# Value products in other PSUM banks, an earlier turn of the second token tile, and a last product and store in two parts

## The edit

The first value product of tile 0 in the first layer of the second block goes to bank 0, the second to bank 4, the third to bank 2. The wait for the last expert sums stands ahead of the third product and of those of tile 1. In both layers the turn of tile 1 (into banks 6 and 7) stands ahead of the third product. In the last layer the last product is made in two parts of 256 columns, in two banks; VectorE takes the statistics of the first 512 columns ahead of scaling tile 0, works on each part by itself, and scales tile 1 in two halves, each of which has a store of its own.

```diff
--- before.py
+++ after.py
@@ -262,6 +262,7 @@
     norm_loaded, rg_loaded = sig("norm_gain_and_shift_landed"), sig("gate_matrices_landed")
     mod_summed = sig("modulation_partial_sums_ready")
     mod_cols_in, sums_read = sig("modulation_columns_landed"), sig("expert_sums_read")
+    last_part = sig("last_product_first_part")
     rms_ready, rms_rooted, rms_inverted = sig("mean_square_ready"), sig("mean_square_rooted"), sig("rms_inverse_ready")
     rms_diagonal, rms_turned, h_ready = sig("rms_diagonal_ready"), sig("scaled_x_turned"), sig("layer_input_ready")
     channels_in = sig("channel_parameters_landed")
@@ -2145,7 +2146,6 @@
                     signal, count = read_at_bank[name]
                     pe.wait_ge(signal.sem, count)
             pe.wait_ge(key_scores_read.sem, kr0 + C)
-            pe.wait_ge(sums_read.sem, len(tiles))
 
         x0 = exped.claim(NT)
 
@@ -2787,6 +2787,9 @@
             rqk.append((weights.add([(w, 0, P, KD)], i * 512, 512, 1), qT if i < 3 else kT, i % 3 * 4))
         rc = weights.add([(w, 0, P, KD)], 5120, 416, 1)
         rmz = weights.add([(w, 0, P, KD)], 5536, 512, 2)
+        def value_bank(n, t):
+
+            return psum[:, (0, 4, 2)[n - rv_.first], :] if layer == 0 and t == 0 else bank(n % RING, t)
         x_k = lambda k: xT[:, k, :]
         four = [(0, 0, 0, P), (0, T, P, P), (1, 0, 2 * P, P), (1, T, 3 * P, P)]
         before = keep.pop("stream") if layer == 0 else keep.pop("layer_end")
@@ -2795,20 +2798,27 @@
         def tensor(pe):
             before["tensor"](pe)
             for t in range(NT):
-                if t:
-                    for half in range(2):
-                        rms_turn(pe, j0 + 1, psum[:, 6 + half, :], half).then_inc(rms_turned.sem, 1)
 
                 pe.wait_ge(h_ready.sem, j0 + t + 1)
                 for g in range(rv_.count):
                     n = rv_.first + g
+                    if t == 0 and g == rv_.count - 1:
+                        for half in range(2):
+                            rms_turn(pe, j0 + 1, psum[:, 6 + half, :], half).then_inc(rms_turned.sem, 1)
+                    if t or g == rv_.count - 1:
+
+                        pe.wait_ge(sums_read.sem, DEPTH * NT)
 
                     pe.wait_ge(landed[n % RING].sem, (n // RING + 1) * 32)
 
                     pe.wait_ge(bank_read[n % RING][t].sem, n // RING)
-                    for o, l, r, first, end in half_products(bank(n % RING, t), rv_, n % RING, t, "tokens", x_k, None):
+                    for o, l, r, first, end in half_products(value_bank(n, t), rv_, n % RING, t, "tokens", x_k, None):
                         last = pe.matmul(o, l, r, start=first, stop=end)
                     last.then_inc(half_done[t].sem, 1)
+            if layer == 0:
+                n = rv_.first + rv_.count - 1
+
+                pe.wait_ge(bank_read[n % RING][0].sem, n // RING + 1)
             product(pe, [(rz, "features", x_k, four)])
             for i, (run, dst, first) in enumerate(rqk):
                 if mod:
@@ -2833,7 +2843,11 @@
                 mod.load_bias(act)
             rms_root(act, j0 + 1)
             rms_on_diagonal(act, j0 + 1)
-            read_out(act, 0, rv_, lambda g, b: act.copy(vt[:, 0, at(g, 512)], b))
+            for g in range(rv_.count):
+                n = rv_.first + g
+
+                act.wait_ge(half_done[0].sem, n + 1)
+                act.copy(vt[:, 0, at(g, 512)], value_bank(n, 0)).then_inc(bank_read[n % RING][0].sem, 1)
             load_norms(act)
             read_both(act, rz, lambda g, half, b: act.activation(az[:, 2 * half:2 * half + 2, :], two(b), ACT.Silu))
             for run, dst, first in rqk:
@@ -3045,9 +3059,46 @@
             last.then_inc(half_done[t].sem, 1)
         j1 = (layer + 1) * NT
 
+        def last_product(pe):
+
+            n = ro.first + 1
+            w = weights.view(n % RING, KD, 512)
+            for c in range(2):
+                if c:
+
+                    pe.wait_ge(bank_read[n % RING][1].sem, n // RING)
+                out = bank(n % RING, 1) if c else psum[:, 6, :]
+                for k in range(KD):
+                    last = pe.matmul(out[:, 0:256], mT[:, k, P:T], w[:, k, c * 256:(c + 1) * 256], start=k == 0,
+                                     stop=k == KD - 1)
+                last.then_inc((half_done[1] if c else last_part).sem, 1)
+
+        def last_residual(dve, c):
+            v, n = chains["vector"], ro.first + 1
+            signal, count = (half_done[1], n + 1) if c else (last_part, 1)
+            dve.wait_ge(signal.sem, count)
+            cols = slice(512 + c * 256, 512 + (c + 1) * 256)
+            out = bank(n % RING, 1) if c else psum[:, 6, :]
+            v(dve.tensor_tensor(mg[:, 1, cols], out[:, 0:256], out_gate[:, cols], ALU.mult))
+            v(dve.tensor_tensor(x[:, 1, cols], x[:, 1, cols], mg[:, 1, cols], ALU.add))
+            v(dve.bn_stats(last_st[:, 2 + c, :], x[:, 1, cols]))
+
+        def last_mean_square(dve):
+            v = chains["vector"]
+            v(dve.bn_aggr(rms_mv[:, :], last_st[:, :, :].rearrange("p a b -> p (a b)")))
+            v(dve.scalar_tensor_tensor(out=rms_var[:, :], in0=rms_mv[:, 0:1], scalar=rms_mv[:, 0:1], in1=rms_mv[:, 1:2],
+                                       op0=ALU.mult, op1=ALU.add))
+            dve.tensor_scalar(rms_var[:, :], rms_var[:, :], RMS_EPS, None, ALU.add).then_inc(rms_ready.sem, 1)
+
+        if layer == DEPTH - 1:
+            last_st = sb([P, 4, 6], name="last_stats")
+
         def tensor(pe):
             for t in range(NT):
                 for g in range(2):
+                    if layer == DEPTH - 1 and (t, g) == (1, 1):
+                        last_product(pe)
+                        continue
                     out_product(pe, g, t)
                     if t == 1 and g == 0 and layer == 0:
                         for half in range(2):
@@ -3064,7 +3115,14 @@
                 rms_mean_square(dve, 0)
             residual(dve, 0, 1)
             if layer == DEPTH - 1:
+                for i in range(2):
+                    chains["vector"](dve.bn_stats(last_st[:, i, :], x[:, 1, i * 256:(i + 1) * 256]))
                 normed_out(dve, 0)
+                last_residual(dve, 0)
+                last_residual(dve, 1)
+                last_mean_square(dve)
+                normed_out(dve, 1)
+                return
             if layer == 0:
                 for half in range(2):
 
@@ -3073,15 +3131,15 @@
                 ins.then_inc(h_ready.sem, 1)
             residual(dve, 1, 1)
             rms_mean_square(dve, 1)
-            if layer == DEPTH - 1:
-                normed_out(dve, 1)
 
         def normed_out(dve, t):
             rms_inverse(dve, j1 + t)
 
             dve.wait_ge(rms_inverted.sem, j1 + t + 1)
-            dve.scalar_tensor_tensor(out=x[:, t, :], in0=x[:, t, :], scalar=rms_sd[:, :], in1=final_gain[:, :],
-                                     op0=ALU.mult, op1=ALU.mult).then_inc(final_normed.sem, 1)
+            for cols in (slice(0, D),) if t == 0 else (slice(0, 512), slice(512, D)):
+                dve.scalar_tensor_tensor(out=x[:, t, cols], in0=x[:, t, cols], scalar=rms_sd[:, :],
+                                         in1=final_gain[:, cols], op0=ALU.mult, op1=ALU.mult)\
+                    .then_inc(final_normed.sem, 1)
 
         def scalar(act):
             rms_root(act, j1)
@@ -3345,12 +3403,12 @@
                             .then_inc(landed[slot].sem, 16)
                 groups(sp, run, body)
 
-            for t in range(NT):
-
-                sp.wait_ge(final_normed.sem, t + 1)
-                sp.dma_start(out[0, t * P:(t + 1) * P, :], x[:, t, :]).then_inc(stored.sem, 16)
+            for i, (t, cols) in enumerate(((0, slice(0, D)), (1, slice(0, 512)), (1, slice(512, D)))):
+
+                sp.wait_ge(final_normed.sem, i + 1)
+                sp.dma_start(out[0, t * P:(t + 1) * P, cols], x[:, t, cols]).then_inc(stored.sem, 16)
             sp.wait_ge(met.sem, 3 * n_stages)
-            sp.wait_ge(stored.sem, 16 * NT)
+            sp.wait_ge(stored.sem, 16 * (NT + 1))
 
         @block.tensor
         def _(pe):
```

## The computation

```python
def peer_ffn(...):
    ...
        u = u_tab[eid]
        act = jax.nn.gelu(jnp.einsum('nhkd,nd->nhk', u, xb).astype(jnp.float32), approximate=False)
        coef = (gw * act).astype(x.dtype)
        return jnp.einsum('nhk,nhkd->nd', coef, v_tab[eid])
...
def hybrid_layer(x, mod, ...):
    shift, scale, gate = jnp.split(mod, 3, axis=-1)
    h = rms_norm(x, norm_g) * (1 + scale[:, None]) + shift[:, None]
    a_qkv, a_z, m_cq, m_ckv, m_kr, m_z, merge = jnp.split(h @ w_in, SPLIT_IDX, axis=-1)
    y_a = dilated_mixer(a_qkv, rel_bias) * jax.nn.silu(a_z)
    y_m = mla_mixer(m_cq, m_ckv, m_kr, q_norm_g, w_uq, kv_norm_g, w_ukv, cos, sin) * jax.nn.silu(m_z)
    g_a, g_m = jnp.split(jax.nn.sigmoid(merge), 2, axis=-1)
    merged = g_a * (y_a @ w_out_a) + g_m * (y_m @ w_out_b)
    return x + gate[:, None] * (merged @ w_o)
...
    for l in range(DEPTH):
        mod = c_act @ w_ada[l] + b_ada[l]
        x = hybrid_layer(x, mod, norm_g[l], w_in[l], ...)
    return rms_norm(x, final_norm_g)
```

## The kernel as it stood

| | before |
|---|---|
| median of 3 runs | 2502.94 us (2501.53 to 2508.19) |
| profiled execution | 2503.82 us, span 2502.0 us |
| TensorE (PE) busy | 2011.0 us, 80% of the span |
| VectorE (DVE) busy | 1375.0 us, 55% |
| ScalarE (ACT) busy | 715.0 us, 29% |
| GpSimd (POOL) busy | 604.8 us, 24% |
| granted TensorE clock, mean | 0.891 |
| moved by DMA | 744.44 MB, mean 298 GB/s |

### One profiled run, no edit

How to read it: one execution, slowest core, us unless ns; L and a number is a source line. 1 busy time by engine, 2 the same in 40 slices (tenths; PEclk the granted TensorE clock), 3 DMA queues, 4 the chain that set the end, 5 groups by cost and what they waited for, 6 DMA issues and landing times. The chain is left out here.

```text
span 2502.0 us, 27950 instructions
## 1 busy us (share of the span) xinstructions
PE 2011.0 (80%) x10229; PEld 1049.1 (42%) x10229; DVE 1375.0 (55%) x3393; ACT 715.0 (29%) x2051; POOL 604.8 (24%) x529
## 2 busy tenths in 40 slices
PE   8998777556868866868866565669998999999998
PEld 5665344111532521432521111126875544886543
DVE  4556865768885468777468875442425422013433
ACT  1132422333363223363233333220023310014230
POOL 0002443444433334434334444410000000000000
PEclk9998899787978887988977778889999999999999
DMA  7636999999999999999999999966723143440431
GB/s 245 227 126 231 397 410 412 420 421 421 418 417 392 419 419 416 419 417 382 417 414 421 421 421 420 415 263 210 279 92 132 41 168 111 172 152 19 158 117 52
DMA packets 187333, 744.44 MB, mean 298 GB/s; under 512 B 26343, under 2 KB 45823, under 8 KB 121657
## 3 DMA queue, kind: packets, MB, share of 16 engines
q0 software_dynamic: 73728, 536.90, 52.0%
q1 hardware_dynamic: 100484, 201.82, 22.6%
q10 hardware_dynamic: 12984, 3.94, 0.8%
HBM read 741.49 MB, written 1.12 MB: 297 GB/s over the span
## 5 line engine op out<-in xcount | busy, mean ns | idle before, releaser
L2133 PE MATMUL psum<-expert_rows,coefs_on_diagonal 64*64 64x512 f32 x4096 | 673.5, 767 | 418.3 <-ACT coefs_on_diagonal L2551 415.2
L2234 DVE SCALAR_TENSOR_TENSOR expert_rows<-expert_rows,x 128x1024 f32<-128x1024 f32 x512 | 627.4, 1226 | 422.2 <-DMA expert_rows<-in_peer_uv,expert_ids 415.2
L2722 POOL DMA_INDIRECT expert_rows<-in_peer_uv,expert_ids x512 | 600.2, 1172 | 1034.5 <-PE psum L2133 771.9
L2133 PEld LDWEIGHTS psum<-expert_rows,coefs_on_diagonal 64*64 64x64 f32 x4096 | 146.3, 158 | 799.7 <-ACT coefs_on_diagonal L2551 601.1
L321 PE MATMUL psum<-xT,ring 128*128 128x256 f32 (+2 forms) x1472 | 323.2, 381 | 1.8 <-DMA ring<-in_mlstm_w_in 1.8
L2541 ACT ACTIVATE gelu_dots<-dots 128x2 f32<-128x2 f32 x256 | 52.1, 203 | 889.2 <-DVE expert_rows L2234 881.3
L321 PEld LDWEIGHTS psum<-xT,ring 128*128 128x128 f32 (+2 forms) x1472 | 268.9, 183 | 58.8 <-issue 13.1
L2551 ACT ACTIVATE coefs_on_diagonal<-ident,coefs 128x128 f32<-128x128 f32 x512 | 177.5, 394 | 8.3
L1806 PEld LDWEIGHTS psum<-xT,ring 128*128 128x128 f32 (+1 forms) x1088 | 131.5, 185 | 77.5 <-issue 77.5
L1806 PE MATMUL psum<-xT,ring 128*128 128x128 f32 (+1 forms) x1088 | 151.1, 291 | 0.0
L2544 ACT ACTIVATE coefs<-gelu_dots,gate_weights 128x1 f32<-128x1 f32 x512 | 123.0, 287 | 8.4
(11 more groups left out here) (429 smaller groups left out, 2008.0 us busy)
## 6 DMA issues: line engine op xcount, KB each, us to landing
ring<-in_w_in SPq DMA_DIRECT2D x64, 1024.0 KB
ring<-in_peer_w_q SPq DMA_DIRECT2D x24, 1024.0 KB
first_modulation_weights<-in_w_ada SPq DMA_DIRECT2D x12, 1024.0 KB, 7.3
ring<-in_mlstm_w_in SPq DMA_DIRECT2D x16, 768.0 KB
ring<-in_w_out SPq DMA_DIRECT2D x12, 1024.0 KB
ring<-in_w_ada SPq DMA_DIRECT2D x12, 1024.0 KB
expert_rows<-in_peer_uv,expert_ids POOLq DMA_INDIRECT x512
ring<-in_rglru_w_in SPq DMA_DIRECT2D x8, 1024.0 KB
```

The lines of the kernel that those rows point to most:

```text
L2133: last = pe.matmul(psum[64 * half:64 * half + 64, 2 * t + m, :], diag[tokens, n % DIAGS, tokens], rows[tokens, at_, D + half * 512:D + (ha ...
L2234: dve.scalar_tensor_tensor(out=rows[:, at_, 0:D], in0=rows[:, at_, 0:D], scalar=1.0, in1=x[:, n // TILE % NT, :], op0=ALU.mult, op1=ALU.mu ...
L2722: pool_.indirect_dma_start(out=rows[:, n % ROWS, :], out_offset=None, in_=table, in_offset=bass.IndirectOffsetOnAxis(ap=ids[:, at_:at_ + 1 ...
```

## Measured

New time over old: 0.9953, so close to no change.

| | before | with the change |
|---|---|---|
| median | 2506.05 us of 7 runs (2501.53 to 2509.33) | 2493.76 us of 7 runs (2487.73 to 2495.39) |
| ratio, 95% interval | | 0.9953 (0.9944 to 0.9963), that is 11.8 us less (9.3 to 14.0) |
| profiled execution, span | 2503.82 us, 2502.0 us | 2492.5 us, 2490.7 us |
| TensorE (PE) busy | 2011.0 us, 80% | 2006.0 us, 81% |
| VectorE (DVE) busy | 1375.0 us | 1375.6 us |

The products are the same ones; what the edits take away is waiting. TensorE's busy time is 5.0 us less at a mean granted clock that is slightly higher. Lines have moved: L2133 is now L2134, L2810 is L2816, L508 is L509, L3083 is L3140.

The account below looks back on a forecast made before the run. The prediction took TensorE as the bound, standing still at both seams only for VectorE. Its terms, 4.0 + 1.84 + 1.84 + 1.0 + 2.0 = 10.7 us, gave 2492.5 us, range 2487 to 2497.5.

Parts of the forecast that it names:

- The first step: First seam, stream to second block: two value products in other banks no longer wait for VectorE's reads, about 4.0 us.
- Banks apart take away about 4.0 of the 4.11 us: First seam: TensorE goes straight on to the value products, about 4.0 us, a few tenths less with late first weights.
- The clock rises earlier, 1 us: Value products at the first seam: without the idle the granted clock may rise earlier, 1 us, between 0 and 2.
- The two holes of 1.84 us behind the turn go, 3.7 us: First seam and layer seam: the second tile's modulation hides under the third value product, 1.84 us at each.
- The end gives 2.0 us: Kernel end: VectorE's work behind the last product halves, 1.6 us; scaling halves cost 0.1, landing gives about 0.5; together 2.0.
- The shift reaches the end: After the seams: weight loads and later stages follow TensorE, so the time won should reach the kernel's end.
- where I had 1.6 less 0.1: Kernel end: multiply, add and statistics fall from 2.9 to 1.3 us, 1.6 us; scaling in halves takes 0.1 us longer.
- where I had 0.5: Last store at the kernel end: half the bytes are left to land, about 0.5 us.

## Afterwards

### Why the prediction was right or wrong

**The main cause.** The kernel lost time at four handovers between TensorE and VectorE. TensorE stood, with products to make, for 4.11 us until VectorE had read the last expert sums and twice for 1.84 us until VectorE had modulated the second token tile; at the end 9.3 us passed from its last matmul until the last tile was normed and stored. The change takes away 2.6, 2.2, 2.1 and 1.9 us at these places, in the two profiled executions 8.8 of 11.3 us. Each part made alone shows the same: with the turn moved alone both holes are gone and the two stretches are 4.1 us shorter (ratio 0.9976, interval 0.9965 to 0.9986); with the banks moved alone the wait falls from 4.11 to 0.47 us (0.9985, 0.9975 to 0.9994); with the end alone in two parts it takes 7.4 us from the last matmul to the end of the span instead of 9.3 (0.9999, 0.9990 to 1.0008, so the times alone can't tell this gain from nothing). Measured in all: 0.9953, or 11.8 us, where 10.7 us were predicted.

**The sum lay close, but two of its terms were mis-sized.** The first step rests on these lines of the trace before, the issue of the first value weights and the last expert matmuls:

```profile
1655.17 46.67 SPq L3344 DMA_DIRECT2D ring<-in_w_in  x8
...
1659.54 3.69 PE L2133 MATMUL psum<-expert_rows,coefs_on_diagonal 64*64 64x512 f32 x16 [2.70 <-ACT coefs_on_diagonal L2551]
```

Step by step:

- *Banks apart take away about 4.0 of the 4.11 us, a few tenths less if the first weights land late.* Mis-sized: 2.6 us in the trace of the change. The wait for the sums went, as argued, but behind it stood the landing of the first value weights: their load is held until all but three expert slots (one gathered row for each of 128 tokens) are summed, and in three traces TensorE's wait for them ended 8.0 to 8.2 us after its issue. In the trace of before the issue lay 8.1 us ahead of the end of the expert matmuls, the last 16 of which took 3.69 us, so by the same measure the weights would have come just in time; in that of the change these took 2.65 us and the issue lay 6.6 us ahead. The granted clock from 1660 to 1662.5 us was 0.50 in the one and 0.70 in the other: where the last expert matmuls ended sooner, TensorE waited for the landing instead. With the load held one slot longer the hole grew from 1.50 to 3.19 us; with it let go one slot sooner it vanished.
- *The clock rises earlier, 1 us.* Mis-sized in that trace: the value products began 3.3 us sooner, but at the lower level, and the clock rose 3.8 us behind their start instead of 3.9. Where the hole was 0.5 us or none, the gain came: with the banks alone 1.3 us, and with the loads let go one slot sooner under the whole change the first two products took 14.25 us instead of 15.68. In these two traces the clock rose 1.2 and 0.9 us behind the start, in the five with a hole of 1.5 us or more 3.8 to 5.2 us; what decides it is not shown.
- *The two holes of 1.84 us behind the turn go, 3.7 us.* Right, and a little more: 2.0 and 2.1 us. From the start of the turn to the next product it took 3.80 us before and 1.79 after; the noted idle time leaves out the 0.2 us in which matmuls that follow each other overlap.
- *The end gives 2.0 us.* Right, 1.9 us: 1.3 us up to the end of the scaling (6.1 to 4.8 us from the last matmul), where I had 1.6 less 0.1. Multiply, add and statistics went from 2.88 to 1.35 us, but the scaling in halves took 0.14 us longer, and about 0.1 us went in small delays. The landing gave 0.6 us, where I had 0.5, a size that no row of the kernel before showed.
- *The shift reaches the end.* Right for waits: in the later stages TensorE's waits were the same ones and as long to within 0.1 us. But the stages in between wander by up to 3.3 us from trace to trace with the granted clock, and 2.5 us of the difference between the two profiled executions lie there and in the first block: 1.6 us of them at one place in the last layer whose code no edit touches. That the sum came so near is in part luck: the terms that the edits made in that trace add up to 8.8 us, not 10.7. The forecast of 2492.5 us was also made from 2502.94 us before, where seven runs of that kernel now give 2506.05.

The stores show a part that did not shrink with their size: 512 KB landed 2.6 us after issue and 256 KB 2.1 us, so that, by an estimate from these two, 1.6 us (2.1 less 0.5) were there at either size. The Trainium skill's page "DMA: Bandwidth & Descriptors", section "Anatomy of one DMA — SWDGE (gpsimd) path", has such a fixed part, about 2.0 us, for transfers issued from GpSimd. These stores were issued from SyncE and show the smaller value, and the measurement decides.

What stays open: how much of the 11.8 us (9.3 to 14.0) the bank change is worth on average. The traces of the whole change and of the banks alone give 2.8 and 5.0 us for it; they differ in the level of the clock around the seam, and each kernel has one trace.

### What to carry to other kernels

When a wait is taken away, look at what else the freed operation needs and when that lands: subtract the issue time of its load from the new start and compare with the landing times of like loads. Small operations that only prepare the other half of the work (a turn, a modulation) belong ahead of the last piece of the first half, so that their chain runs beneath it. For effects of 2 us in 2,500, cut the traces at fixed points and compare stretches; the time of a whole run wanders by more.

### What the runs showed of the hardware that was not expected

The same code took between 3.55 and 6.81 us at one place, with the granted clock. In the last layer TensorE stands for 2.27 us ahead of the second attention in all seven traces. Behind this six matmuls of 512 columns took 5.11 us in the kernel before and 2.74 us in the one with only the end changed, at a granted clock of 0.61 and 1.00 over the next 5 us; with the four matmuls ahead of them it was 6.81 us in the kernel before, 3.55 us in two traces and 5.2 us in four. The Trainium skill's page "TensorE: Matmul & The Clock Gate", section "What's actually happening", says that the number of matmuls at the lower level varies from run to run for the same kernel. The traces agree, as far as kernels with the same code at this place show it: the same ten matmuls took 3.55, 5.2 or 6.81 us. The stretch from VectorE's first copy of the second tile's values in the last layer to the last matmul took 372.6 us at a mean granted clock of 1.000 and 375.0 to 375.9 us at 0.991. TensorE's waits there were the same in the kernel before and with the change.
